# The band masks of the attention: GpSimd selects in place of a VectorE product with a table

**Profiler page.** How to read it: one execution, slowest core, us unless ns; L and a number is a source line. 1 busy time by engine, 2 the same in 40 slices (tenths; PEclk the granted TensorE clock), 3 DMA queues, 4 the chain that set the end, 5 groups by cost and what they waited for, 6 DMA issues and landing times.

```text
span 1644.6 us, 26928 instructions; the slowest of 8 cores (1633.6 to 1644.6 us)
## 1 busy us (share of the span) xinstructions
PE 1528.6 (93%) x8534; PEld 719.9 (44%) x8534; DVE 949.6 (58%) x1607; ACT 775.7 (47%) x1349; POOL 144.7 (9%) x355
## 2 busy tenths in 40 slices
PE   3957999899999999999998999989999999999996
PEld 1423444444444444444444444444444444444443
DVE  2654556557655676547666475656765566554752
ACT  3633466345643456425573356534564355642531
POOL 3001100111000100001000110001100010000100
PEclk9968999999999999999999999999999999999998
DMA  9996998567422964238533485326741285423641
GB/s 201 217 214 123 233 243 207 140 206 230 149 63 72 285 200 136 66 126 261 170 99 95 167 244 142 96 71 223 233 141 52 83 281 193 135 81 136 214 122 59
DMA packets 73289, 263.50 MB, mean 160 GB/s; under 512 B 8128, under 2 KB 8256, under 8 KB 73024
## 3 DMA queue, kind: packets, MB, share of 16 engines
q1 hardware_dynamic: 58032, 207.24, 40.3%
q0 software_dynamic: 15120, 54.53, 15.3%
HBM read 244.96 MB, written 41.94 MB: 174 GB/s over the span
## 4 chain that ended last, share of the span: by engine, by line
PE 78%; DVE 7%; issue 5%; DMA 5%; ACT 3%; POOL 0%; DVEq 0%; SPq 0%; ACTq 0%; POOLq 0%
PE ps L774 36%; PE ps L731 16%; PE ps L619 13%; PE ps L745 6%; DMA xt<-x 3%; DMA wsl<-w_in 2%; PE ps L615 2%; DVE stmp L986 2%; PE ps L583 1%; ACT PT L844 1%; PE ps L645 1%; DVE t L994 1%; DVE Sst L990 1%; DVE ubf L929 1%; PE ps L661 1%
## 5 line engine op out<-in xcount | busy, mean ns | idle before, releaser
L774 PE MATMUL ps<-shared,wsl 128*128 128x512 bf16 x2816 | 618.1, 381 | 5.3 <-DVE actT L1027 3.8
L774 PEld LDWEIGHTS ps<-shared,wsl 128*128 128x128 bf16 x2816 | 275.1, 98 | 334.3 <-issue 11.3
L731 PE MATMUL ps<-wsl,actT 128*128 128x512 bf16 x1408 | 339.7, 389 | 6.2 <-DVE xt L1001 5.2
L890 ACT ACTIVATE shared<-ps,csts 128x512 f32<-128x512 f32 x176 | 136.7, 776 | 267.0 <-PE ps L774 266.8
L619 PE MATMUL ps<-uT,wsl 128*128 128x512 bf16 x1088 | 243.5, 381 | 2.3 <-ACT uT L804 1.4
L731 PEld LDWEIGHTS ps<-wsl,actT 128*128 128x128 bf16 x1408 | 133.6, 100 | 161.5 <-issue 22.7
L1017 DVE SCALAR_TENSOR_TENSOR shared<-ps,csts,shared 128x511 f32<-128x511 f32 x176 | 131.5, 747 | 107.7 <-ACT carry L893 107.0
L619 PEld LDWEIGHTS ps<-uT,wsl 128*128 128x128 bf16 x1088 | 104.8, 98 | 128.9 <-issue 9.5
L780 ACT ACTIVATE ubf<-xt 128x1024 bf16<-128x1024 f32 x96 | 100.9, 1051 | 126.7 <-DVE xt L1007 72.7
L929 DVE SCALAR_TENSOR_TENSOR ubf<-xt,stat,nw3s 128x1024 bf16<-128x1024 f32 x64 | 82.2, 1284 | 119.8 <-POOL stat L1051 116.0
L1019 DVE SCALAR_TENSOR_TENSOR shared<-ps,csts,shared 128x510 f32<-128x510 f32 x176 | 131.8, 749 | 19.0 <-DVE shared L1017 0.9
(11 more groups left out here) (112 smaller groups left out, 1597.0 us busy)
## 6 DMA issues: line engine op xcount, KB each, us to landing
wsl<-wscr SPq DMA_DIRECT2D x329, 512.0 KB, 4.9
wscr<-wsl SPq DMA_DIRECT2D x47, 512.0 KB, 11.7
xt<-x POOLq DMA_DIRECT2D x28, 512.0 KB, 8.4
out<-xt POOLq DMA_DIRECT2D x28, 512.0 KB, 7.2
wsl<-w_in POOLq DMA_DIRECT2D x11, 512.0 KB, 16.7
wsl<-w_gate POOLq DMA_DIRECT2D x11, 512.0 KB, 29.0
wsl<-w_up POOLq DMA_DIRECT2D x11, 512.0 KB, 24.1
wsl<-w_down POOLq DMA_DIRECT2D x10, 512.0 KB, 11.3
```

What stands on the lines that cost most here:

```text
L731: m = e.matmul(ps[bank], lhsT=actT[:, c, cols(s)], rhs=w[:, fc, :], start=(c == 0), stop=(c == NFC - 1))
L774: m = e.matmul(ps[bank], lhsT=w[:, kc, cols(c % 2)], rhs=vT[:, kc, :], start=(kc == 0), stop=(kc == KC - 1))
L890: e.activation(out=cA[c % 2], in_=src, func=AF.Identity, scale=convw[:, c, 2:3], bias=convb[:, c:c + 1])
```

**Starting point.**

| what | before |
| --- | --- |
| time, median of 3 runs | 1645.3 us (1645.21 to 1645.77) |
| time of the profiled execution | 1646.18 us |
| span of the slowest core in it (all: 1633.6 to 1644.6) | 1644.6 us |
| TensorE (PE) busy | 1528.6 us, 93% |
| VectorE (DVE) busy | 949.6 us, 58% |
| ScalarE (ACT) busy | 775.7 us, 47% |
| GpSimd (POOL) busy | 144.7 us, 9% |
| mask product on DVE (L962), 64 instructions | 43.8 us busy |
| chain that ended last | PE 78%, DVE 7%, issue 5%, DMA 5%, ACT 3%, POOL 0% |

**Computes.**

```python
def sliding_window_attention_with_sinks(q, k, v, sinks):
    # q (B,S,8 heads,64); k, v (B,S,2 heads,64): four query heads share a key head
    # blocks of 128 queries; each reads its own and the previous 128 keys
    scores = jnp.einsum('bnqhgd,bnkhd->bnhgqk', qb, kb) * scale
    dist = qi + ATT_BLOCK - kj
    band = (dist >= 0) & (dist < WINDOW)              # WINDOW = 128
    mask = band[None] & (key_pos >= 0)[:, None, :]
    scores = jnp.where(mask[None, :, None, None], scores, -jnp.inf)
    m = jnp.maximum(jnp.max(scores, axis=-1, keepdims=True), sink)
    p = jnp.exp(scores - m)
    denom = jnp.sum(p, axis=-1, keepdims=True) + jnp.exp(sink - m)
    return jnp.einsum('bnhgqk,bnkhd->bnqhgd', p / denom, vb)

def reference(x, ...):
    proj = rmsnorm(x, norm_mix_w) @ w_in
    o_hg = silu(hg) * rmsnorm(hgrn2_chunkwise(q_hg, k_hg, v_hg, log_f))
    o_att = sliding_window_attention_with_sinks(aq, ak, av, sinks)
    h = x + concat([o_hg, o_att]) @ w_out
    v = rmsnorm(h, norm_ffn_w)
    gate = causal_depthwise_conv(v @ w_gate, conv_w, conv_b)
    h = h + (silu(gate) * (v @ w_up)) @ w_down
    return rmsnorm(h, final_norm_w)
```

**Patch.** The tile PT of a unit (two key blocks, 128 partitions x 1024) was masked by one VectorE product with the bf16 table `amask`, which was made once at the start by GpSimd selects and VectorE copies. Now GpSimd masks PT in place with two `affine_select` of 128x512, one for each key block, and the second increments the semaphore `g_P` that `pv` waits for. The first block of the sequence has one key block, and one select. The table, the VectorE copies that made it, and the memsets and selects behind them are gone. In each engine's order the step `sc` stands where the plan has it; GpSimd had nothing to do in it before.

```diff
--- before.py
+++ after.py
@@ -413,7 +413,6 @@
         ones = sb("ones", [P, P], BF16)
         scanmask = sb("scanmask", [P, T], F32)
         hmask = sb("hmask", [P, P], F32)
-        amask = sb("amask", [P, 2, 4, P], BF16)
 
         shared = sb("shared", [P, 8 * T], F32)
         eb = sb("eb", [P, 4, T], F32)
@@ -483,14 +482,14 @@
         a_aq, a_vt, a_ak, a_akc = sem("a_aq"), sem("a_vt"), sem("a_ak"), sem("a_akc")
         a_Sbf, a_osq, a_rl, a_rs = sem("a_Sbf"), sem("a_osq"), sem("a_rl"), sem("a_rs")
         a_P, a_mxb, a_cy, a_sl = sem("a_P"), sem("a_mxb"), sem("a_cy"), sem("a_sl")
-        v_c0, v_cst, v_mask = sem("v_c0"), sem("v_cst"), sem("v_mask")
+        v_c0, v_cst = sem("v_c0"), sem("v_cst")
         v_n1, v_n2, v_fin = sem("v_n1"), sem("v_n2"), sem("v_fin")
         v_fC, v_fD, v_fB, v_kt = sem("v_fC"), sem("v_fD"), sem("v_fB"), sem("v_kt")
         v_q, v_va = sem("v_q"), sem("v_va")
         v_sT, v_st, v_S, v_t1, v_mx = sem("v_sT"), sem("v_st"), sem("v_S"), sem("v_t1"), sem("v_mx")
-        v_P, v_den, v_rec, v_oa = sem("v_P"), sem("v_den"), sem("v_rec"), sem("v_oa")
+        v_den, v_rec, v_oa = sem("v_den"), sem("v_rec"), sem("v_oa")
         v_down, v_op, v_c1, v_c2, v_bd, v_act = sem("v_down"), sem("v_op"), sem("v_c1"), sem("v_c2"), sem("v_bd"), sem("v_act")
-        g_ms, g_id, g_cst, g_am, g_e1, g_r1 = sem("g_ms"), sem("g_id"), sem("g_cst"), sem("g_am"), sem("g_e1"), sem("g_r1")
+        g_ms, g_id, g_cst, g_P, g_e1, g_r1 = sem("g_ms"), sem("g_id"), sem("g_cst"), sem("g_P"), sem("g_e1"), sem("g_r1")
         g_e2, g_r2, g_ef, g_rf = sem("g_e2"), sem("g_r2"), sem("g_ef"), sem("g_rf")
         g_va0, g_b1, g_b2 = sem("g_va0"), sem("g_b1"), sem("g_b2")
 
@@ -655,7 +654,7 @@
                         e.wait_ge(v_oa, n_u(t, s - 1, 0))
                     elif s > 0:
                         e.wait_ge(a_mxb, n_s(t, s - 1))
-                    e.wait_ge(v_P, n_u(t, s, kvh))
+                    e.wait_ge(g_P, n_u(t, s, kvh))
                     for j in range(4):
                         for bi, (mi, slot) in enumerate(blks):
                             m = e.matmul(ps[pv_bank(kvh)][:, j * 65:j * 65 + 65], lhsT=PT[kvh][:, mi, cols(j)], rhs=vaug[:, slot, kvh, :], start=(bi == 0), stop=(bi == len(blks) - 1))
@@ -913,10 +912,6 @@
                 kind, t = step[0], step[1]
                 xb = t % 2
                 if kind == "masks":
-                    e.wait_ge(g_am, 1)
-                    e.tensor_copy(out=amask[:, 0], in_=stmp[:]).then_inc(v_mask, 1)
-                    e.wait_ge(g_am, 2)
-                    e.tensor_copy(out=amask[:, 1], in_=stmp[:]).then_inc(v_mask, 1)
                     e.wait_ge(g_cst, 1)
                 elif kind in ("n1s", "n2s"):
                     s = step[2]
@@ -953,13 +948,6 @@
                     h = step[2]
                     e.wait_ge(a_fX, n_s(t, h))
                     e.tensor_tensor(out=ktT[:, h, :], in0=fA[h], in1=fB[h], op=ALU.mult).then_inc(v_kt, 1)
-                elif kind == "sc":
-                    s, kvh = step[2:]
-                    e.wait_ge(a_P, n_u(t, s, kvh))
-                    pt, am = (PT[kvh][:, 1], amask[:, 1]) if t == 0 and s == 0 else (PT[kvh][:].rearrange("p m q -> p (m q)"), amask[:].rearrange("p m h q -> p (m h q)"))
-                    if t == 0 and s == 0:
-                        am = am.rearrange("p h q -> p (h q)")
-                    e.tensor_tensor(out=pt, in0=pt, in1=am, op=ALU.mult).then_inc(v_P, 1)
                 elif kind == "pv":
                     s, kvh = step[2:]
                     n = n_u(t, s, kvh)
@@ -1067,24 +1055,26 @@
                 if kind == "masks":
                     cast(NW)
                     e.memset(scanmask[:], 1.0)
-                    e.memset(stmp[:], 1.0).then_inc(g_ms, 1)
                     e.memset(hmask[:], 1.0).then_inc(g_ms, 1)
                     e.wait_ge(g_ms, 2)
-                    e.affine_select(out=stmp[:], in_=stmp[:], pattern=[[0, 4], [-1, P]], compare_op=ALU.is_ge, fill=0.0, base=-1, channel_multiplier=1).then_inc(g_am, 1)
-                    e.wait_ge(g_ms, 3)
                     e.affine_select(out=hmask[:], in_=hmask[:], pattern=[[1, P]], compare_op=ALU.is_ge, fill=0.0, base=0, channel_multiplier=-1).then_inc(g_ms, 1)
                     e.memset(scanmask[:].rearrange("p (c t) -> p c t", t=64)[:, :, 0:1], 0.0)
                     e.memset(ones[:], 1.0)
-                    e.wait_ge(v_mask, 1)
-                    e.memset(stmp[:], 1.0).then_inc(g_ms, 1)
-                    e.wait_ge(g_ms, 5)
-                    e.affine_select(out=stmp[:], in_=stmp[:], pattern=[[0, 4], [1, P]], compare_op=ALU.is_ge, fill=0.0, base=0, channel_multiplier=-1).then_inc(g_am, 1)
+                    e.wait_ge(g_ms, 3)
                     e.memset(hmask[0:64, 64:128], 0.0)
                     e.memset(Sst[:], 0.0)
                     e.memset(Sbf[0][:], 0.0)
                     e.memset(bnd[:], 0.0)
                     e.memset(akT[:, 0:P], 0.0)
                     e.memset(vaug[:], 1.0).then_inc(g_cst, 1)
+                elif kind == "sc":
+
+                    s, kvh = step[2:]
+                    pt = PT[kvh][:].rearrange("p m (h q) -> p m h q", q=P)
+                    e.wait_ge(a_P, n_u(t, s, kvh))
+                    if not (t == 0 and s == 0):
+                        e.affine_select(out=pt[:, 0], in_=pt[:, 0], pattern=[[0, 4], [-1, P]], compare_op=ALU.is_ge, fill=0.0, base=-1, channel_multiplier=1)
+                    e.affine_select(out=pt[:, 1], in_=pt[:, 1], pattern=[[0, 4], [1, P]], compare_op=ALU.is_ge, fill=0.0, base=0, channel_multiplier=-1).then_inc(g_P, 1)
                 elif kind == "n1q":
                     rstd(4 * step[2], a_q1, g_e1, g_r1, n_s(t, step[2]))
                 elif kind == "n2q":
```

**After the run.** About level: a run takes 0.37% more time than it did.

The kernel with the selects takes 1651.7 us (median of five executions, 1649.5 to 1652.8) against 1645.4 us: a ratio of 1.0037, with a 95% interval of 1.0024 to 1.005. It is slower by 6 us where the prediction had it faster by 4. Some executions are slow ones, in which the cores of one die or both show a lower granted clock, and all times and ratios here are of the others.

What follows compares the result with a forecast made beforehand. The prediction took TensorE to bound the input stage, where masking counts only where TensorE waits. Closed waits (minus 5.8 us) and longer masks (plus 2.1 us) gave minus 3.7 us: 1641.6 us, range 1638 to 1649 us.

Steps and rivals of the forecast that it cites:

- the making of the table: At the kernel's start: the table's making was taken as not on the path; no time was counted for it.
- the price of GpSimd: First unit of a tile: longer masking, 1.28 us against 0.69, costs TensorE 0.3 us in each of seven tiles, plus 2.1 us.
- strongest way to the other side: Input stage: selects of 1.0 us hold TensorE about 2 us in every tile, 1655 us; slower overall had chance 0.18.
- The late output of VectorE: Input stage: mask ahead of the previous unit's denominator delays TensorE's transpose; 17 waits should all close, minus 5.8 us.
- the sum: Whole kernel: minus 5.8 us of closed waits plus 2.1 us of longer masking, or minus 3.7 us.
- the others to have room: Other units of the stretch: 1.4 to 2.4 us between exponential and value product, which 1.4 us of masking just fits.

**Why the prediction was wrong.**

**What cost the time.** The main cause of the slower kernel is where the selects stand in GpSimd's order in the first tile. There GpSimd also issues the weight loads, and each waits until TensorE is done with the tile in its slot and that tile's write-back has landed. In the kernel before those waits held nothing up. With the masks behind them, a select that could have begun at 60.8 us began at 66.9, TensorE waited 5.5 us for it in the slowest core, and the granted clock fell with the wait: a group of eight matmuls took 3.57 us in place of 1.90. A second wait, of 2.0 us at the last unit in place of 0.9, is not of this cause: it stays at 2.0 us when the loads are moved away. The input stage of the first tile went from 23.5 to 28.7 us. Three runs show it. With the selects in the first tile alone the kernel was slower by 0.43% (0.29 to 0.58); with the selects in all tiles but the first it was no slower (ratio 1.0001, 0.9992 to 1.0011); with all selects on GpSimd but four weight loads held back behind the last of them in the first tile it was no slower either (1.0001, 0.9991 to 1.001), and the input stage of the first tile took 23.2 us.

The Trainium skill says, in "TensorE: Matmul & The Clock Gate", section "Architectural detail: the array is 16× 32×32, not 1× 128×128", that "GPSIMD is per-Q7 strict FIFO", and in "DMA: Bandwidth & Descriptors", section "Anatomy of one DMA — SWDGE (gpsimd) path", that a DMA's wait on a semaphore happens on the sequencer that issues it. This trace agrees with both together: the select begins at 66.93 us, 0.54 us behind the load that waited, and 6.1 us after its own input was ready.

**The step that failed.** The prediction read one input stage, that of the second tile, and took the masking engine as free whenever the exponential was done. That held for tiles 1 to 7, where GpSimd's order has no loads among the selects. For the first tile it looked only at the making of the table, and it put the price of GpSimd at "0.3 us, once in each of seven tiles"; the term for the first tile was left out altogether, and it was 5.2 us. Its strongest way to the other side, a select of 1.0 us, was not the one that came: the selects took 0.635 us in bf16, as assumed.

**What was right, and what was luck.** The late output of VectorE was a real wait: 5.8 us in 17 waits before, 0.2 us in one after. The input stages of tiles 1 to 7 went from 168.1 to 164.6 us, minus 3.5, where the sum said minus 3.7. That this agrees so well is luck. The sum's gain of 5.8 us held three waits of the first tile as well (1.0 us); in tiles 1 to 7 alone the transposes came 5.8 us earlier by the starts of TensorE's groups (0.83 us in each). The price was too low: the prediction had 2.1 us, for the first unit of each tile, and took the others to have room; TensorE waited 3.7 us for masks in these tiles, in the first and also in the last unit of each, and by the starts of its groups the value products came 5.4 us later in all (0.33 and 0.44 us in each tile). A gain that was not in the sum made up for it: 0.44 us in each tile, 3.1 us in all, most of it because a projection no longer waited for a product of VectorE that had stood behind the mask.

**Why even this gain did not reach the end.** This is the second step that failed. The sum ended with the input stage and took what is won there as won. But in the mixer stages, where the recurrence and the output projection are done, TensorE waits often, and the granted clock falls to 1.2 GHz there, mostly once or twice per stage: 66.3 us with one fall, 67.9 to 68.0 with two. The selects did not change a stage with one fall (66.3 us in both kernels), but two falls came in 28 of 56 stages in place of 15, and the seven stages sum to 3.2 us more. This is a matter of the tiles' period, not of the masks. With the old masks and two matmuls of 0.43 us together left out in the MLP stage of seven tiles, the falls rose just so (32 of 56, the stages plus 2.9 us) and the time did not move (ratio 0.9997, 0.9978 to 1.0015). With the selects from the second tile on and two matmuls of that size added, the falls went from 32 to 21 of 56 and the stages from 471.0 to 468.5 us. Over all executions compared, the mean granted clock went from 0.9752 to 0.9731 with the selects from the second tile on, which is 3.4 us of 1640. That the period matters is shown; by what rule the falls follow it, and whether a still shorter period would keep its gain, is open. The kernel with the two matmuls added has only two times that can be compared, so its total is weak evidence and its stages carry the reading. The 1.0 us in the first tile's mixer stage was not examined.

The Trainium skill, in "TensorE: Matmul & The Clock Gate", section "What's actually happening", has the array's clock at 2.4 GHz or at 1.2 GHz by how busy TensorE has been. The rows of this case agree in the two levels, 3.57 us against 1.90 for eight matmuls of the same kind, the first after a wait of 5.5 us.

**What to carry to other kernels.**

Before work goes to an idle engine, read what stands ahead of it in that engine's own order, in every phase of the program and the first one above all: 9% busy said that GpSimd had time, and not that it was free at 60.8 us. A wait of an engine off the critical path costs nothing until something urgent is put behind it; issued behind the last select, 19 us later, the loads cost nothing that shows (1646.3 us, beside 1646.2 us with the first tile masked by VectorE and the loads where they were). A run that is to price such a move must be looked at in its trace: the same edit without the selects left the loads at their old time, and so priced nothing. And a saving of half a microsecond per tile has to be followed through the next stage in which the clock falls: here 3.5 us were won and 3.2 us given back.

**What the runs showed of the hardware that was not expected.**

- Adding 0.43 us of matmuls to seven tiles and leaving 0.43 us out of seven tiles both left the time of an otherwise equal kernel within 0.1% (1646.7 and 1646.2 us, on two chips; 1647.1 and 1646.0 us), since the falls of the granted clock in the mixer stages went the other way (21 and 32 of 56 stages with two falls).
- A select of 128x512 on GpSimd took 624 to 647 ns in all 126 instances of the slowest core, with VectorE at work beside many of them. At the start of the kernel before, a cast on VectorE of the same shape took 0.61 us and then 2.01 us. GpSimd was setting tiles in memory beside both, for 0.3 us in the first case and for 1.7 us without a pause in the second:

```profile
30.27 0.61 DVE L917 CAST amask<-stmp 128x512 bf16<-128x512 f32 x1 [2.65 <-POOL stmp L1073]
32.40 2.01 DVE L919 CAST amask<-stmp 128x512 bf16<-128x512 f32 x1 [1.51 <-POOL stmp L1081]
```

No run takes this pair apart further.
